# Storing finished output tiles when they are ready instead of after the last sum, in a one-core decoder step

## What was changed

The deferred function is gone. SyncE issues a tile's stores as soon as its x3 is counted: tiles 0, 1, 2 and the samples each at their own place in PLAN. For the last tile's second half SyncE issues all four stores, and ScalarE none. The number of stores, their shapes and their bytes stay the same.

```diff
-            def store_rows():
-
-                for j in range(NT - 1):
-                    natural_order = y_all[cols(j), :].rearrange("(j c i) d -> c j i d", j=4, c=4)
-                    for c in range(4):
-                        sp.dma_start(natural_order[c], x1[32 * c:32 * c + 32, j, :]).then_inc(y_out, 16)
-                sp.dma_start(y_all[cols(NT), :], x1[0:S, NT, :]).then_inc(y_out, 16)
...
                         sp.wait_ge(x3_ok, 4 * (i + 1))
                         if j == NT:
-                            sp.wait_ge(y_done, NT)
-                            store_rows()
+                            sp.dma_start(y_all[cols(j), :], x1[0:S, j, :]).then_inc(y_out, 16)
+                        else:
+                            natural_order = y_all[cols(j), :].rearrange("(j c i) d -> c j i d", j=4, c=4)
+                            for c in range(4):
+                                sp.dma_start(natural_order[c], x1[32 * c:32 * c + 32, j, :]).then_inc(y_out, 16)
                 elif e[0] == "gate" and e[1] % 2:
                     half = slice(512 * (e[1] // 2), 512 * (e[1] // 2) + 512)
                     sp.wait_ge(x3_ok, 4 * REST[NT - 1] + e[1] + 1)
                     natural_order = y_all[cols(NT - 1), half].rearrange("(j c i) d -> c j i d", j=4, c=4)
-                    for c in range(4 if e[1] == 1 else 2):
+                    for c in range(4):
                         sp.dma_start(natural_order[c], x1[32 * c:32 * c + 32, NT - 1, half]).then_inc(y_out, 16)
...
-                elif what == "gate" and args[0] == 3:
-                    half = slice(512, 1024)
-                    act.wait_ge(x3_ok, 4 * REST[NT - 1] + 4)
-                    natural_order = y_all[cols(NT - 1), half].rearrange("(j c i) d -> c j i d", j=4, c=4)
-                    for c in range(2, 4):
-                        act.dma_start(natural_order[c], x1[32 * c:32 * c + 32, NT - 1, half]).then_inc(y_out, 16)
```

More of the change, by code:

```diff
@@ L581, in load_p @@
                 sp.dma_start(p_read, p_t[:, :, cols(j)]).then_inc(pt_in, 16)
-            def store_rows():
-                for j in range(NT - 1):
-                    natural_order = y_all[cols(j), :].rearrange("(j c i) d -> c j i d", j=4, c=4)
-                    for c in range(4):
-                        sp.dma_start(natural_order[c], x1[32 * c:32 * c + 32, j, :]).then_inc(y_out, 16)
-                sp.dma_start(y_all[cols(NT), :], x1[0:S, NT, :]).then_inc(y_out, 16)
-            rest_order = list(REST)
             sp.dma_start(gl, w_gkl).then_inc(gl_in, 16)
@@ L612, in _ @@
                 both.setdefault(last_job(b), []).append(s)
+            rest_order = list(REST)
             for e in PLAN:
```

## What the kernel has to compute

```python
def _layer(x, p, S0, ...):
    ...
    x1 = _layernorm(DEEPNORM_ALPHA * x + m @ w_o, ln1_g, ln1_b)
    x2 = _layernorm(DEEPNORM_ALPHA * x1 + _peer(x1, peer_wq, peer_keys, peer_u, peer_v), ln2_g, ln2_b)
    x3 = x2 + (p @ w_pe) * jax.nn.sigmoid(x2 @ w_pg)
    return x3, S_new, va_n[:, L - c:]

# in _peer, for a block of 128 tokens: 8 heads, top 16 of each
    h = jax.nn.gelu(jnp.einsum('thkd,td->thk', u_tab[idx], xb))
    return jnp.einsum('thk,thkd->td', gate * h, v_tab[idx])
```

## The kernel as it stood

| | before |
|---|---|
| median time | 1889.34 us |
| the profiled execution's own time | 1888.74 us |
| its span in the trace | 1886.9 us |
| TensorE busy | 1422.8 us, 75% |
| VectorE busy | 1168.1 us, 62% |
| GpSimd busy | 999.5 us, 53% |
| ScalarE busy | 406.0 us, 22% |
| moved by DMA | 673.22 MB, mean 357 GB/s |
| chain that ended last | PE 41%, DMA 28%, DVE 12%, POOL 11% |

### Its profile

One profiled execution on the slowest core, in us unless ns is written; L12 is line 12 of the kernel. 1 busy time (PEld: TensorE's weight loads), 2 busy tenths in 40 slices (PEclk: granted clock), 3 DMA queues, 4 the chain that ended last, 5 costly groups with the idle time before them and its releaser, 6 DMA issues.

```text
span 1886.9 us, 19845 instructions
## 1 busy us (share of the span) xinstructions
PE 1422.8 (75%) x6728; PEld 888.1 (47%) x6728; DVE 1168.1 (62%) x2989; ACT 406.0 (22%) x829; POOL 999.5 (53%) x1054
## 2 busy tenths in 40 slices
PE   9999999899878798989894896455733345674566
PEld 7888887776544466557551563022401011241113
DVE  1110224878877666676678665878887877776521
ACT  2320201124431122322111222112322211221010
POOL 0000000546655556565566766677777776767761
PEclk9999999999987899899897998676766566586588
DMA  7335551999999999999999999999999999999994
GB/s 292 134 128 213 217 180 62 331 413 402 411 412 411 412 410 411 391 412 409 401 382 405 390 410 412 410 408 409 408 410 408 407 408 379 406 370 409 409 387 192
DMA packets 171889, 673.22 MB, mean 357 GB/s; under 512 B 19423, under 2 KB 22623, under 8 KB 157966
## 3 DMA queue, kind: packets, MB, share of 16 engines
q0 software_dynamic: 149760, 545.33, 73.2%
q1 hardware_dynamic: 21958, 126.50, 17.4%
q10 hardware_dynamic: 72, 0.13, 0.0%
HBM read 664.48 MB, written 7.41 MB: 356 GB/s over the span
## 4 chain that ended last, share of the span: by engine, by line
PE 41%; DMA 28%; DVE 12%; POOL 11%; issue 6%; ACT 1%; POOLq 0%; DVEq 0%; SPq 0%
DMA at<-in_v_tab,idxV 19%; PE PJ L1525 15%; DMA at<-in_u_tab,idx 9%; PE Y L1586 8%; PE PJ L1417 6%; POOL at L726 5%; POOL at L717 5%; DVE at L1291 5%; PE PJ L1401 4%; PE PJ L1424 3%; DMA at<-in_w_blk 1%; DVE at L1219 1%; PE PJ L1487 1%; PE PJ L1393 1%; PE PJ L1489 0%
## 5 line engine op out<-in xcount | busy, mean ns | idle before, releaser
L717 POOL DMA_INDIRECT at<-in_u_tab,idx x512 | 492.2, 961 | 550.6 <-DVEq L1274 322.9
L1291 DVE CUSTOM_DVE_ANT_0 at<-at,XD 128x1024 f32<-128x1024 f32 x512 | 616.2, 1216 | 212.6 <-DMA at<-in_u_tab,idx 200.4
L1586 PE MATMUL Y<-at,at 128*32 128x512 f32 x2048 | 359.0, 829 | 389.5 <-DMA at<-in_v_tab,idxV 389.5
L726 POOL DMA_INDIRECT at<-in_v_tab,idxV x512 | 488.8, 955 | 295.2 <-PE Y L1586 161.9
L1525 PE MATMUL PJ<-at,at 128*128 128x256 f32 (+1 forms) x1792 | 413.2, 390 | 5.6 <-DVE at L1141 2.3
L1525 PEld LDWEIGHTS PJ<-at,at 128*128 128x128 f32 x1792 | 341.4, 193 | 83.6 <-issue 21.2
L1586 PEld LDWEIGHTS Y<-at,at 128*32 128x32 f32 x2048 | 74.1, 134 | 586.8 <-issue 585.4
L1417 PE MATMUL PJ<-at,at 128*128 128x256 f32 (+2 forms) x960 | 223.0, 392 | 5.9 <-DVE at L1198 4.4
L1417 PEld LDWEIGHTS PJ<-at,at 128*128 128x128 f32 (+2 forms) x960 | 169.6, 179 | 62.3 <-issue 14.8
L1401 PE MATMUL PJ<-at,at 128*128 128x256 f32 (+1 forms) x640 | 145.3, 387 | 0.0
L1401 PEld LDWEIGHTS PJ<-at,at 128*128 128x128 f32 (+1 forms) x640 | 110.0, 174 | 37.0 <-issue 9.2
(11 more groups left out here) (213 smaller groups left out, 1277.1 us busy)
## 6 DMA issues: line engine op xcount, KB each, us to landing
at<-in_w_blk SPq DMA_DIRECT2D x72, 1024.0 KB, 7.9
at<-in_w_q SPq DMA_DIRECT2D x16, 1024.0 KB, 7.8
at<-in_w_o SPq DMA_DIRECT2D x8, 1024.0 KB, 7.8
at<-in_u_tab,idx POOLq DMA_INDIRECT x512, 11.5
at<-in_v_tab,idxV POOLq DMA_INDIRECT x512, 11.4
at<-in_state SPq DMA_DIRECT2D x4, 1024.0 KB, 8.6
out_st_s<-at SPq DMA_DIRECT2D x4, 1024.0 KB, 8.9
at<-in_w_pg SPq DMA_DIRECT2D x2, 2048.0 KB, 14.0
```

What stands on the lines that cost most here:

```text
L717: pool.indirect_dma_start(ubuf[slot], None, u_tab, bass.IndirectOffsetOnAxis(rows_of, 0)).then_inc(u_in[slot], 16)
L726: pool.indirect_dma_start(vbuf[slot], None, v_tab, bass.IndirectOffsetOnAxis(rows_of, 0)).then_inc(v_in[slot], 16)
L1291: v.tensor_tensor_reduce(out=t, in0=t, in1=XD[:, :], scale=1.0, scalar=0.0, op0=ALU.mult, op1=ALU.add, accum_out=hraw[:, n % 2, k:k + 1]). ...
L1586: last = mm(Y[32 * c:32 * c + 32, s, :], wpadV[d // PAIR % 2][:, g, :], vbuf[slot][:, 512 * s:512 * s + 512], start=False, stop=final)
```

## Forecast, written ahead of the run

The prediction took DMA transfers as the bound where the stores went. It added 3.8 us for moved bytes and 0.5 us at the end: 1889.3 + 4.3 = 1893.6 us, range 1890.0 to 1897.0 us.

## Timing with the edit

The edit cost 0.59% of the run time.

| | before | after |
|---|---|---|
| median time | 1890.24 us (1888.74 to 1891.4, 4 runs) | 1900.59 us (1899.99 to 1902.28, 4 runs) |
| ratio to before, 95% interval | | 1.0059 (1.0047 to 1.0070) |
| the profiled execution's own time | 1888.74 us | 1900.68 us |
| its span | 1886.9 us | 1898.2 us |
| last `x3` instruction (start) | 1881.25 us | 1892.75 us |

The kernel became 0.59% slower, which is 11.2 us of 1890 (interval 8.9 to 13.2 us; the medians differ by 10.4 us), where 4.3 us were forecast. The busy times of the engines hardly moved (VectorE 1168.1 and 1169.2 us, TensorE 1422.8 and 1419.5 us): what grew is waiting.

The account below looks back on a forecast made before the run.

Parts of the forecast that it names:

- DMA sets the pace where the stores went: Where three of four prompt-tile stores go: transfers set the pace, DMA engines busy at 409 and 386 GB/s.
- the stores were next to free at the end: After the last sum, before the change: twelve 128 KB stores delay nothing, in a stretch with DMA share 0.23.
- the price of the moved bytes: Stores moved forward: 1.57 MB meet full DMA engines and cost 1.57 MB / 409 GB/s = 3.8 us.
- The strongest counter-case: Moved writes fill gaps where gathers wait for buffers or indices; nearly all absorbed, only the tail remains: 1889.2 us.
- The term for the last half tile: At the end: four issues in a row on SyncE end near 1884.3 us, 0.5 us later than now.

Follow-up runs that it names:

- the kernel without early stores: The kernel before, with only the last half tile's four stores all issued by SyncE; other stores stay behind the last sum: 1890.01 us, ratio 1.0008.

## Looking back

### Why the prediction was wrong

The main cause of the 11.2 us: each store of a finished tile runs on only four of the 16 DMA engines, because its destination's outermost dimension is 4. A tile's 128 packets of 4 KB take 32 x 159 ns = 5.1 us from each of these four, while every gather spreads over all sixteen (the share is 1.03 of 16 engines where the gathers run) and has landed only when the last of them is through. Around the second tile's store the v gathers took 17.0 us to land instead of 12.0 us. The stores were then recut so that the same bytes went out at the same places of the program on other numbers of engines. On sixteen, with the rows of y in another order, the kernel was only 3.6 us (0.19%, interval 1.3 to 5.7 us) slower than before; on eight, with every row where it belongs, 5.7 us (3.4 to 7.9 us); on four, as changed, 11.2 us (8.9 to 13.2 us); on two 18.1 us (13.6 to 22.7 us).

Point by point:

- That DMA sets the pace where the stores went was right. Before, the 100 us from 1200 us on showed a share of 1.03 at 409 GB/s, and afterwards TensorE waited 17.9 us more for v rows between 1100 and 1850 us.
- That the stores were next to free at the end was right. Before, they went out in a stretch with a DMA share of 0.23, while TensorE and VectorE worked on the last tile. With them gone from there the last gather was issued 12.0 us later than before and the span ended 11.3 us later, so the end gained 0.7 us at most.
- **The step that failed is the price of the moved bytes.** The prediction divided 1.57 MB by the rate of all sixteen engines and got 3.8 us. That is the price of a store that spreads evenly, and with the stores on sixteen engines the whole kernel was 3.6 us slower. That the two agree so closely is in part luck: the interval is 1.3 to 5.7 us, and that kernel too won 2.7 us back on the way. For stores on four engines the term is 3 x 5.1 = 15.3 us of the engines that every gather waits for; the whole change cost 11.2 us. 2.8 us of the difference show in the traces: near 1651 us the kernel before holds its gathers up for a sum on TensorE (GpSimd idle for 6.45 us), and the changed kernel, 8.4 us late by then, only for 3.67 us. The rest of the difference was not traced.
- The number was in a row that the prediction cited. It took the share of 0.23 at the end only as a sign that the stores delayed nothing there. But twelve stores were issued one behind the other, 0.98 us each, and still the share was 0.26 at 100 GB/s while they alone were moving: four engines were full and twelve got nothing. The same number that made the stores cheap at the end made them dear in the middle.
- The strongest counter-case, that gaps between gathers absorb nearly all of the writes, came true for the 2.8 us above alone. Elsewhere the late gathers made new gaps. A v gather that took 16.99 us held up the sum, the sum held up the buffer, GpSimd sat idle for 6.08 us, and DMA fell to 236 GB/s for 5 us.
- The term for the last half tile, 0.5 us slower with SyncE alone, was not seen. From the last x3 to the end of the span it was 5.2 us before and 5.0 us after. With that part alone changed the ratio was 1.0008 (0.9994 to 1.0021), which is -1.1 to +4.0 us and fits zero as well as 0.5 us.
- Direction right, size not: 11.2 us against 4.3 us, and the time of 1900.6 us lies above the range's end of 1897.0 us.

The Trainium skill ("DMA: Bandwidth & Descriptors", section "Why a DMA increments its semaphore by 16 and not by 1") has the rule for the number of engines: the largest number up to 16 that divides the slowest dimension of both patterns. The packets counted in this case's profiles agree for all four forms (4, 16, 8 and 2 engines per store). The same page of the Trainium skill, section "Queues, rings and completion order", says that an engine takes turns between the queues that it has work for; this case's transfer records agree: SyncE's queue moved about 50 GB/s for 10 us in the middle, half of the 100 GB/s that it reached alone at the end. By that rule the 5.1 us are spread over 10 us: the four engines split their time between store and gathers.

What stays open: how the 3.6 us that are left with sixteen engines divide between the bytes, the last half tile and the samples' store was not measured. The last 1 to 2 us of the gathers' lateness appear only behind gather 1000 of 1040, where the samples' 32 KB store lies, also with sixteen engines (1.0 us); the kernel without early stores doesn't show them (-0.6 us at gather 1000 and at the last), and whether it is that store was not tried. On two engines the same sum gives 3 x 10.2 = 30.5 us, of which only 18.1 us showed, and the v gathers around the second tile's store took 18.4 us to land, 1.4 us more than on four; why not more was not traced.

### What to carry to other kernels

Before pricing a transfer that is to run beside others, count the engines that it uses: read its DMA share in a stretch where it runs alone and more of it is always queued (0.25 is four engines of 16), or look at the outermost dimension of both its sides, and price it as bytes / (engines x 25.8 GB/s), the rate of one engine here (4 KB in 159 ns). A stream that spreads over all engines is delayed by the most loaded one and not by the mean. Take the sum as an upper estimate: 3.6, 5.7, 11.2 and 18.1 us showed here of 3.8, 7.6, 15.3 and 30.5 us. When such a store has to go out early, cut it so that it spreads (8 rows per store here took half of the loss away), or leave it to a stretch where nothing waits for DMA.

### What the runs showed of the hardware that was not expected

- A store of 32 partitions to a destination of 4 x 8 x 1024 used 4 engines; 8 partitions to 8 rows used 8; 16 partitions to 2 x 8 x 1024 used 2; 32 partitions to 32 rows used 16.
- With two queues at work, a quarter of the engines overloaded left the core's total at 404 to 415 GB/s around the first store. The loss shows in landing times at once (17.0 us instead of 12.0 us around the second store), and in the total only once the buffers are used up (236 GB/s, 5 to 10 us behind that store's end). That the other twelve engines run ahead on later gathers meanwhile is inferred from these figures.
- From SyncE an issue took a median 978 ns for 128 KB at the end of the kernel before, and 616 ns for the same store in the middle of the changed kernel; with sixteen engines its four issues for the second tile took 1.75 us in all.
